# The last waits for output transfers moved from SyncE's queue to GpSimd's

**Profile.** One profiled execution on the slowest core, in us unless ns is written; L12 is line 12 of the kernel. 1 busy time (PEld: TensorE's weight loads), 2 busy tenths in 40 slices (PEclk: granted clock), 3 DMA queues, 4 the chain that ended last, 5 costly groups with the idle time before them and its releaser, 6 DMA issues.

```text
span 1488.0 us, 17155 instructions
## 1 busy us (share of the span) xinstructions
PE 1297.9 (87%) x6328; PEld 655.2 (44%) x6328; DVE 346.9 (23%) x719; ACT 308.5 (21%) x638; POOL 233.8 (16%) x389
## 2 busy tenths in 40 slices
PE   8999988878878888899998999899888888888782
PEld 7743333333333333678776544633333333333331
DVE  3631100000100014553417542601000001000003
ACT  3211111111111113333335442111111111111110
POOL 1011111111111102032232220111111111111110
PEclk8999989999988999999999999999999999999996
DMA  9779999999999998312046212989999999999995
GB/s 360 279 296 397 403 406 403 412 411 409 405 407 410 403 416 322 125 57 87 31 157 241 68 30 102 416 318 395 400 406 407 411 403 413 412 408 393 406 401 205
DMA packets 56796, 477.39 MB, mean 321 GB/s; under 512 B 11197, under 2 KB 12477, under 8 KB 31082
## 3 DMA queue, kind: packets, MB, share of 16 engines
q1 hardware_dynamic: 38446, 433.74, 72.4%
q0 software_dynamic: 15504, 33.98, 7.3%
q10 hardware_dynamic: 2796, 8.97, 1.6%
HBM read 464.34 MB, written 28.04 MB: 331 GB/s over the span
## 4 chain that ended last, share of the span: by engine, by line
DMA 48%; PE 45%; DVE 4%; issue 2%; SPq 1%; ACT 0%; POOLq 0%; POOL 0%; DVEq 0%; ACTq 0%
DMA pair<-in_moe_w_up 41%; PE ps L1729 15%; PE ps L2047 4%; PE ps L1586 3%; PE ps L1588 3%; PE ps L1587 3%; DMA ring<-in_moe_w_up 3%; PE ps L1738 3%; DMA qk<-yb 2%; PE ps L1985 1%; PE ps L2001 1%; PE ps L1658 1%; PE ps L1961 1%; PE ps L1670 1%; PE ps L1604 1%
## 5 line engine op out<-in xcount | busy, mean ns | idle before, releaser
L1729 PE MATMUL ps<-pair,xT 128*64 128x512 f32 x352 | 174.9, 655 | 48.7 <-DMA pair<-in_moe_w_up 48.7
L1729 PE MATMUL ps<-ring,xT 128*64 128x512 f32 x352 | 172.6, 648 | 42.5 <-issue 33.9
L1407 DVE SCALAR_TENSOR_TENSOR nat<-nat,slot_gate,ps 64x512 f32<-64x512 f32 x64 | 47.3, 739 | 692.9 <-ACT nat L970 692.9
L1729 PE MATMUL ps<-third_pair,xT 128*64 128x512 f32 x320 | 163.2, 669 | 42.2 <-issue 27.4
L676 POOL DMA_INDIRECT yb<-nat,scol x64 | 59.6, 931 | 774.4 <-DVE nat L1403 774.4
L1730 PE MATMUL ps<-pair,xT 128*64 128x512 f32 x352 | 175.3, 656 | 0.0
L1730 PE MATMUL ps<-ring,xT 128*64 128x512 f32 x352 | 173.1, 649 | 0.0
L970 ACT ACTIVATE nat<-ps 64x512 f32<-64x512 f32 x64 | 38.0, 594 | 612.8 <-PE ps L1730 612.8
L1730 PE MATMUL ps<-third_pair,xT 128*64 128x512 f32 x320 | 163.6, 671 | 0.0
L1738 PE MATMUL ps<-qk,hidT 128*64 128x512 f32 x336 | 153.1, 598 | 1.2 <-ACT hidT L947 1.2
L1739 PE MATMUL ps<-qk,hidT 128*64 128x512 f32 x336 | 153.2, 598 | 0.0
(11 more groups left out here) (220 smaller groups left out, 1855.2 us busy)
## 6 DMA issues: line engine op xcount, KB each, us to landing
qk<-in_moe_w_down SPq DMA_DIRECT2D x42, 2048.0 KB, 40.2
ring<-in_moe_w_gate SPq DMA_DIRECT2D x22, 2048.0 KB, 34.4
ring<-in_moe_w_up SPq DMA_DIRECT2D x22, 2048.0 KB, 38.8
ring<-in_moe_w_down SPq DMA_DIRECT2D x22, 2048.0 KB
pair<-in_moe_w_gate SPq DMA_DIRECT2D x22, 2048.0 KB
pair<-in_moe_w_up SPq DMA_DIRECT2D x22, 2048.0 KB, 39.0
third_pair<-in_moe_w_gate SPq DMA_DIRECT2D x20, 2048.0 KB
third_pair<-in_moe_w_up SPq DMA_DIRECT2D x20, 2048.0 KB
```

What stands on the lines that cost most here:

```text
L1407: return V.scalar_tensor_tensor(out=hidden, in0=silu, scalar=slot_gate[:, bass.ds(j, 1)], in1=ps[0:BLK, GU_BANK, :], op0=ALU.mult, op1=ALU ...
L1729: mm(ps[BLK:P, GU_BANK, :], rows, gate[:, at], start=(k == 0), stop=(k == KT - 1))
```

**Starting point.**

| what | value |
|---|---|
| time, median of 3 runs | 1487.78 us |
| lowest and highest of them | 1482.38 and 1489.82 us |
| the profiled execution's own time | 1489.82 us |
| its span in the trace | 1488.0 us |
| mean granted TensorE clock | 0.942 |
| busy: TensorE matmul, VectorE, ScalarE, GpSimd | 87%, 23%, 21%, 16% |
| DMA, mean over the span | 321 GB/s |

**Task.**

```python
def reference(x_prompt, x_sample, cache_pool, cache_k, cache_v, ...):
    xp, xs = x_prompt, x_sample
    for i in range(DEPTH):                       # DEPTH = 2
        hp, hs = rms_norm(xp, norm_mix[i]), rms_norm(xs, norm_mix[i])
        if i % N_MIXERS == 0:
            yp, stp = pool_mix(hp, zero_hist, 0, ...)
            ys, sts = pool_mix(hs, cache_pool[a], PAST_LEN, ...)
        else:
            yp, kp, vp = attn_prompt(hp, ...)
            ys, ks_, vs_ = attn_sample(hs, cache_k[a], cache_v[a], ...)
        xp, xs = xp + yp, xs + ys
        xp = xp + hier_moe(rms_norm(xp, norm_ffn[i]), *moe_args)
        xs = xs + hier_moe(rms_norm(xs, norm_ffn[i]), *moe_args)
    return (xp, xs, state_pool_prompt, state_pool_sample, k_prompt, v_prompt, k_sample, v_sample)
```

**Modification.** The seven waits for output transfers leave SyncE's program. GpSimd's program gets the same seven at its end, with the wait for `rows_out` first instead of last.

```diff
@@ block.sync
                 else:
                     load_rows(1)
 
-            sp.wait_ge(v_out, 16 * 2 * NT)
-            for i in range(NT):
-                sp.wait_ge(k_out[i], 32)
-            sp.wait_ge(rows_out, 32 + 16 * NT)
-
 
         @block.gpsimd
         def _(pool):
@@ end of block.gpsimd
             hide_later_chunk(PAIRS * TILES - 1)
             experts(1)
+
+            pool.wait_ge(rows_out, 32 + 16 * NT)
+            pool.wait_ge(v_out, 16 * 2 * NT)
+            for i in range(NT):
+                pool.wait_ge(k_out[i], 32)
```

**Outcome.** The edit cost 0.63% of the run time.

The change made the kernel slower: 1494.23 us (median of 7 runs, 1493.03 to 1499.61) against 1487.9 us (median of 7 runs, 1482.05 to 1489.82). The ratio is 1.0063, with a 95% interval of 1.0044 to 1.0084; on 1487.9 us that is 9.4 us, between 6.5 and 12.5 us. The ratio is taken over the fast runs, of which 32 with the change are on record (median 1496.81 us), and so it is not the quotient of the two medians above, which lie 6.3 us apart. The profiled execution took 1499.38 us, with a span of 1497.6 us.

The account below looks back on a forecast made before the run. The prediction took the end of the program, behind the last store, as the bound: 1487.8 us plus 0.5 us for GpSimd stepping through six met waits gave 1488.3 us, with a range of 1482.5 to 1492.5 us.

Parts of the forecast that it names:

- nothing but the tail changes: Whole kernel: the change acts only behind the last store; no transfer, buffer or order of computation moves.
- whichever engine waits for the stores, the end follows their landing: End of the program: the stores land when they did, and only about 0.5 us is added behind the last landing.
- GpSimd was free: End of GpSimd's program: its expert work was done at 1466.87 us, some 19 us before the last addition ends.
- the six waits that had long been met: GpSimd's end: v_out and five of k_out now follow rows_out, costing 1.8 us at most, likelier about 0.5 us.
- The slower rival that was named: Behind the last landing: GpSimd passes each met wait in 1.3 us, 7.8 us in all, giving 1495.6 us; chance of slower 0.06.

**Why the prediction was wrong.**

The main cause of the outcome: GpSimd closes the program with a DRAIN of 9.46 us. Before, it ran from 1466.9 to 1476.4 us, in the shadow of the last additions and stores. With the waits on GpSimd it starts when the last store has landed, at 1487.9 us, and the span ends at 1497.6 us. Building the changed kernel without that DRAIN brought the time back to that of the kernel before (ratio 0.9996, interval 0.9979 to 1.0014).

- **That nothing but the tail changes** held. The last addition ends at 1485.71 us where it ended at 1485.56 us; the other rows of the end, from 1466 us on, start within 0.2 us of where they did.
- **That whichever engine waits for the stores, the end follows their landing** failed; this is the wrong step. It put about 0.5 us more behind the landing, and the traces show 9.5 us more there (9.9 us from GpSimd's branch to the end of the span, against 0.4 us from SyncE's). It read the end as a landing and a meeting of 0.2 us, because SyncE stood only 0.2 us at the block's end. But that short wait said only that all other engines were already through their closing work, GpSimd's 9.46 us among it. The same seven waits on ScalarE showed no cost (ratio 0.9996, interval 0.9982 to 1.001), since ScalarE's DRAIN behind the landing took 8 ns. So the home of the wait does matter: by what its engine must still do behind it.
- **That GpSimd was free** was true of its expert work, done by 1466.87 us, and wrong of its program: the row of its DRAIN at the block's end, 9462 ns from 1466.9 us on, stood in the profile before. It is not counted as busy, so the busy shares, the timeline and the chain of work that ended last leave it out; the view of line 117, the block's end, has it. GpSimd's slack was thus not the 19 us between its work and the last addition, but 11.4 us, from the DRAIN's end to SyncE's close.
- **That the six waits that had long been met (all but the one for the stores of x and the pooling states) are stepped through behind the landing, for about 0.5 us,** was wrong in order and of no weight: they were built into three instructions of 42 to 43 ns, which GpSimd had passed by 1467.3 us.
- **The slower rival that was named,** in which GpSimd passes those six waits in slow steps of 1.3 us behind the landing, came close in its sum, 7.8 us against a measured 9.4 us, by luck: its mechanism did not occur.
- **The size** follows from the trace: a DRAIN of 9.46 us. The steps of 0.1 to 0.2 us on either side of it, from the branch to the DRAIN and from the DRAIN to the meeting, the kernel before had on SyncE as well. The measured 9.4 us (6.5 to 12.5) agrees. A late wait on GpSimd for VectorE's last addition, with all output waits left on SyncE, left SyncE standing 7.6 us at the end; its time rose by more than that (ratio 1.0086, interval 1.0059 to 1.0113, or 8.8 us at least), and the cause of the rest stays open. A wait for the second addition, which lets the DRAIN end 1.6 us ahead of SyncE's close, showed no loss (ratio 1.0005, interval 0.9988 to 1.0022).

The Trainium skill, page "Perfetto Trace Analysis", section "Sequencer-only Instruction (DRAIN, etc)", says that the profiled start of such an instruction is when its semaphores are met, so that its duration is execution and not waiting. For the DRAIN the traces agree: with the waits on GpSimd its row starts at 1487.9 us, behind the branch that waits for the landing at 1487.7 us, and lasts 9462 ns as it does when it starts at 1466.9 us. For one other row of GpSimd they do not. In the kernel before, the semaphore row of line 735, which waits for the last scatter, starts at 1464.5 us and lasts 2.36 us, until that scatter lands at 1466.8 us (started at 1463.91 us, 2.91 us to its landing), so its duration holds a wait. That the DRAIN's holds none is seen from its sameness at every start, and not from the rule alone. The row (count: duration in ns min/median/max, first and last start in us):

```profile
L735 POOLq EVENT_SEMAPHORE  x2: 2363/2630/2898, 577.3 to 1464.5; - x2
```

**What to carry to other kernels.**

Before a wait is moved to another engine, read what that engine still does behind it, up to the program's last meeting, in the view of the block's end line: work that the profile does not count as busy can be hidden there. Let GpSimd finish early and put the last waits on an engine with a short close; here 9.46 us had to lie ahead of the last landing. A closing wait of 0.2 us on one engine tells that the others were early, not that they have little to close.

**What the runs showed of the hardware.**

GpSimd's closing DRAIN took 9462 ns in all five traces that have one, to the nanosecond. It did so when GpSimd's last scatter had just landed (start 1466.9 us) and when GpSimd had started no work for some 20 us (start 1487.9 us). So its length is not that of work under way; what it consists of, these runs do not show. Nor is it the price of any DRAIN of GpSimd: the one at the start of the kernel before, 0.3 us into the span, took 179 ns. The closing DRAINs of SyncE, VectorE and ScalarE took 8 to 163 ns. TensorE's took 2545 to 2574 ns and began ahead of the end of its last matmuls, some 28 us ahead of the end of the span in the kernel before.

The Trainium skill, page "PSUM — Partial Sum Buffer", section "Engine vs sequencer instructions", says that a drain "waits for the engine to go fully idle". That bears on what a drain assures; its time here was 9.46 us even on an engine that had started no work for some 20 us.
